# A decoder block on eight cores: the hi-hi and hi-lo products joined into one product per step, in two halves of a PSUM bank

## The diff under test

The operands' hi and lo parts are already side by side in memory (x), or are now viewed so (the ring of weights). For `vv`, one product of 512 columns multiplies x_hi with w_hi and w_lo of both heads, w_lo's result in the first half of the bank and w_hi's in the second; the third product, x_lo x w_hi, adds to the first half. For u, z_a, z_b and the gates, on cores with exactly two tiles, w_hi meets x_hi and x_lo of both tiles in one product, and w_lo x x_hi adds to the second half. The evacuation then sums the two halves: ScalarE copies one half out (for `vv` with the scale), VectorE adds the other; for u, z and the gates a further VectorE multiplication by 1/rms follows.

```diff
+        self.halved = ("u", "za", "zb", "ga", "gb") if self.n == 2 * P else ()
...
     def after(j):                      # ScalarE
+        if kind == "vv":
+            act.wait_ge(s.job_done, j + 1)
...
+            act.activation(m.v[:, 2 * tile * P:2 * (tile + 1) * P], m.job_bank[j][:, 0:2 * P], ACT.Copy,
+                           scale=m.root[:, tile:tile + 1]).then_inc(s.v_half_done, 1)
+        if kind in plan.halved:
+            act.wait_ge(s.job_done, j + 1)
...
+            act.activation(place, m.job_bank[j][:, 2 * P:4 * P], ACT.Copy).then_inc(s.low_copied, 1)
...
     def evacuate(j):                   # VectorE
-            ins = dve.tensor_scalar(m.v[:, 2 * tile * P:2 * (tile + 1) * P], bank[:, 0:2 * P], m.root[:, tile:tile + 1], None, ALU.mult)
+            place = m.v[:, 2 * tile * P:2 * (tile + 1) * P]
+            dve.wait_ge(s.v_half_done, plan.v_halves[j])
+            ins = dve.scalar_tensor_tensor(place, bank[:, 2 * P:4 * P], m.root[:, tile:tile + 1], place, ALU.mult, ALU.add)
...
+            if kind in plan.halved:
+                dve.wait_ge(s.low_copied, plan.halves_of[j])
+                dve.tensor_tensor(by_tile(place), own_ps, by_tile(place), ALU.add).then_inc(s.halves_added, 1)
+                dve.wait_ge(s.halves_added, plan.halves_of[j])
+                own_ps = by_tile(place)
             ins = dve.tensor_tensor(by_tile(place), own_ps, own_rstd, ALU.mult)
...
     def multiply(j, part):             # TensorE
-                pe.matmul(by_tile(out), x_hi, hi, start=start, stop=False)
-                pe.matmul(by_tile(out), x_hi, lo, start=False, stop=False)
-                ins = pe.matmul(by_tile(out), x_lo, hi, start=False, stop=stop)
+                halves = m.job_bank[j].rearrange("p (h s c) -> p h s c", h=2, s=2)
+                if stop:
+                    pe.matmul(halves[:, 0], x_lo, m.ring_hi[:, pair, k], start=False, stop=False)
+                ins = pe.matmul(halves, x_hi, m.ring_both[:, :, pair, k], start=start, stop=stop)
+                if not stop:
+                    pe.matmul(halves[:, 0], x_lo, m.ring_hi[:, pair, k], start=False, stop=False)
...
+                if kind in plan.halved:
+                    halves = m.job_bank[j].rearrange("p (h t c) -> p h t c", h=2, t=2)
+                    if stop:
+                        pe.matmul(halves[:, 1], w_lo, hi, start=False, stop=False)
+                    ins = pe.matmul(halves, w_hi, m.x_both[:, :, k, plan.own], start=start, stop=stop)
+                    if not stop:
+                        pe.matmul(halves[:, 1], w_lo, hi, start=False, stop=False)
```

More of the change, by code:

```diff
@@ L357, in count @@
         self.late_w = self.job_w("u", 0)
+        self.v_halves = {j: n + 1 for n, j in enumerate(e[1] for e in self.events if e[0] == "evac" and self.jobs[e[1]][0] == "vv")}
+        self.halves_of = {j: n + 1 for n, j in enumerate(e[1] for e in self.events if e[0] == "evac" and self.jobs[e[1]][0] in self.halved)}
         self.last_x_job = max(j for j, (kind, _, _, _) in enumerate(self.jobs) if kind in ("k", "q", "v", "vv"))
@@ L533, in __init__ @@
         x = words("x", 2 * keys * KT * P, dt=F32R).rearrange("p (t h k c) -> p h k t c", h=2, k=KT, c=P)
-        self.x_hi_all, self.x_lo_all = x[:, 0], x[:, 1]
+        self.x_both, self.x_hi_all, self.x_lo_all = x, x[:, 0], x[:, 1]
         self.x_hi, self.x_lo = self.x_hi_all[:, :, 0:tiles], self.x_lo_all[:, :, 0:tiles]
[L536 to L539, removed]
+        assert all(plan.at["w_hi0"] == plan.at["raw0"] + FIRST_WEIGHTS * KT * P for plan in plans)
+        raw = words("raw", FIRST_WEIGHTS * KT * P, "raw0").rearrange(by_k, s=FIRST_WEIGHTS, k=KT)
+        self.ring_both = words("w", 2 * FIRST_WEIGHTS * KT * P, "raw0", F32R).rearrange(
+            "p (h s k c) -> p h s k c", h=2, s=FIRST_WEIGHTS, k=KT)
+        self.ring_hi = self.ring_both[:, 1]
+        self.weights, self.w_lo, self.w_hi = ([x[:, i] for i in range(FIRST_WEIGHTS)]
+                                              for x in (raw, self.ring_both[:, 0], self.ring_hi))
         self.sum = words("first_sum", CHUNK_K * CW)
@@ L558, in __init__ @@
         self.x_hi, self.x_lo = (x[:, :, 0:keys] for x in (first.x_hi_all, first.x_lo_all))
+        self.x_both = first.x_both
         self.rstd_flat = words("rstd", keys * P)
@@ L564, in __init__ @@
         late = range(early, len(plan.raw_late) if plan.split_own else early)
-        self.ring_hi, self.ring_lo = first.ring_hi, first.ring_lo
+        self.ring_hi, self.ring_both = first.ring_hi, first.ring_both
         self.w_hi, self.w_lo = (ring[:early] + [words(f"{x}{i}", KT * P, by_k, F32R, k=KT) for i in late]
@@ L656, in __init__ @@
         self.gelu_done = sem("gelu_done")
+        self.low_copied, self.halves_added = sem("low_copied"), sem("halves_added")
+        self.v_half_done = sem("v_half_done")
         self.v_read = sem("v_read")
@@ L887, in after @@
     def after(j):
-        kind, i, _, _ = plan.jobs[j]
+        kind, i, _, run = plan.jobs[j]
         slot = m.slot
+        if kind == "vv":
+            tile = run[0]
+            act.wait_ge(s.job_done, j + 1)
+            if i == 0:
+                act.wait_ge(s.root_x_done, 1 + sum(b <= tile for _, b in plan.runs))
+            elif tile + 1 == plan.keys:
+                act.wait_ge(s.pv_done, 2 * i * nb)
+            act.activation(m.v[:, 2 * tile * P:2 * (tile + 1) * P], m.job_bank[j][:, 0:2 * P], ACT.Copy,
+                           scale=m.root[:, tile:tile + 1]).then_inc(s.v_half_done, 1)
+        if kind in plan.halved:
+            act.wait_ge(s.job_done, j + 1)
+            if kind == "zb":
+                act.wait_ge(s.gated, i + 1)
+            elif kind == "ga":
+                act.wait_ge(s.gated, KT + i + 1)
+            place = slot[{"u": "u", "za": "m", "zb": "m", "ga": "mh", "gb": "o"}[kind]][:, i]
+            act.activation(place, m.job_bank[j][:, 2 * P:4 * P], ACT.Copy).then_inc(s.low_copied, 1)
         if kind == "u":
@@ L1114, in evacuate @@
             tile = run[0]
-            if i and tile + 1 == plan.keys:
-                dve.wait_ge(s.pv_done, 2 * i * nb)
-            ins = dve.tensor_scalar(m.v[:, 2 * tile * P:2 * (tile + 1) * P], bank[:, 0:2 * P], m.root[:, tile:tile + 1], None, ALU.mult)
+            place = m.v[:, 2 * tile * P:2 * (tile + 1) * P]
+            dve.wait_ge(s.v_half_done, plan.v_halves[j])
+            ins = dve.scalar_tensor_tensor(place, bank[:, 2 * P:4 * P], m.root[:, tile:tile + 1], place, ALU.mult, ALU.add)
         elif kind in "kv":
@@ L1364, in multiply @@
                 pair = slice(plan.slot_of[w] - 1, plan.slot_of[w] + 1)
-                hi, lo = (x[:, pair, k] for x in (m.ring_hi, m.ring_lo))
                 x_hi, x_lo = (x[:, k, run[0]] for x in (m.x_hi, m.x_lo))
-                pe.matmul(by_tile(out), x_hi, hi, start=start, stop=False)
-                pe.matmul(by_tile(out), x_hi, lo, start=False, stop=False)
-                ins = pe.matmul(by_tile(out), x_lo, hi, start=False, stop=stop)
+                halves = m.job_bank[j].rearrange("p (h s c) -> p h s c", h=2, s=2)
[4 more added lines that the diff above has]
+                    pe.matmul(halves[:, 0], x_lo, m.ring_hi[:, pair, k], start=False, stop=False)
             elif split:
@@ L1377, in multiply @@
                     hi, lo, place = m.x_hi[:, k, tiles], m.x_lo[:, k, tiles], by_tile(out)
-                pe.matmul(place, w_hi, hi, start=start, stop=False)
-                pe.matmul(place, w_hi, lo, start=False, stop=False)
-                ins = pe.matmul(place, w_lo, hi, start=False, stop=stop)
+                if kind in plan.halved:
[5 more added lines that the diff above has]
+                        pe.matmul(halves[:, 1], w_lo, hi, start=False, stop=False)
+                else:
+                    pe.matmul(place, w_hi, hi, start=start, stop=False)
+                    pe.matmul(place, w_hi, lo, start=False, stop=False)
+                    ins = pe.matmul(place, w_lo, hi, start=False, stop=stop)
             else:
```

## The computation

```python
h = rms_norm(x, norm_in)
u_a, v_a, z_a, q_b, k_b, v_b, z_b, gate_a, gate_b = split(h @ w_in)       # each 2048 x 1024
y_a = gelu(u_a) * (tril(w_s) @ rms_norm(gelu(v_a), norm_v) + b_s) * silu(z_a)   # chunks of 128
y_b = stick_breaking_attention(q_b, k_b, v_b) * silu(z_b)                  # 8 heads of 128, causal
merged = sigmoid(gate_a) * (y_a @ w_o_gmlp) + sigmoid(gate_b) * (y_b @ w_o_sb)
return rms_norm(x + merged @ w_out, norm_final)
```

## Baseline

| what | value |
|---|---|
| time, median of 3 runs | 656.69 us |
| the profiled execution's own time | 655.67 us |
| span of its slowest core, core 2 | 653.9 us |
| spans of cores 0 to 7 | 643.4, 614.3, 653.9, 636.3, 639.5, 618.8, 608.4, 641.0 us |
| core 2, TensorE products busy | 643.2 us (98%) |
| core 2, TensorE weight loads busy | 588.7 us (90%) |
| core 2, VectorE, ScalarE, GpSimd busy | 45%, 31%, 23% |
| core 2, chain that ended last | TensorE 95% |
| core 2, weight load of lines 1367 to 1369 | 193 ns each |
| core 2, plain fp32 product with 512 columns (line 1419) | 593 ns each |

### One profiled run, no edit

The page is one execution under the profiler, slowest core; times in us unless marked ns, Lnnn a source line. Parts: engine busy times, 40 slices in busy tenths (PEclk is TensorE's granted clock), DMA queues, the critical chain, the costliest instruction groups (busy, mean ns, idle before and its releaser), DMA issues.

```text
span 653.9 us, 10338 instructions; the slowest of 8 cores (608.4 to 653.9 us)
## 1 busy us (share of the span) xinstructions
PE 643.2 (98%) x4346; PEld 588.7 (90%) x4346; DVE 292.7 (45%) x473; ACT 201.5 (31%) x310; POOL 147.7 (23%) x140
## 2 busy tenths in 40 slices
PE   8999999999999999999999999999999999999995
PEld 4889897797999987999988899999899999999984
DVE  3768353634223214222223242276356666556652
ACT  5625203303101103100202120065473555444422
POOL 0000016525211303230211410010048990000000
PEclk9899999999999999999999999998989889898899
DMA  7640013000100101100101100195544444554541
GB/s 227 230 129 1 1 65 128 1 34 34 65 1 1 65 1 64 65 1 2 65 1 64 33 33 1 49 325 166 189 156 148 170 180 167 184 170 161 183 170 65
DMA packets 18518, 62.08 MB, mean 95 GB/s; under 512 B 2082, under 2 KB 3106, under 8 KB 18466
## 3 DMA queue, kind: packets, MB, share of 16 engines
q1 hardware_dynamic: 18178, 60.84, 27.0%
q10 hardware_dynamic: 288, 0.52, 0.2%
HBM read 60.31 MB, written 1.05 MB: 94 GB/s over the span
## 4 chain that ended last, share of the span: by engine, by line
PE 95%; DMA 2%; issue 1%; ACT 1%; POOL 1%; DVE 0%; SPq 0%; POOLq 0%; ACTq 0%
PE bank L1378 18%; PE bank L1379 17%; PE bank L1380 17%; PE bank L1367 8%; PE bank L1368 8%; PE bank L1369 8%; PE bank L1444 4%; PE bank L1419 4%; PE bank L1427 2%; DMA first_x_raw<-x_parts 1%; PE bank L1312 1%; PE bank L1314 1%; PE bank L1313 1%; PE bank L1340 1%; PE bank L1339 1%
## 5 line engine op out<-in xcount | busy, mean ns | idle before, releaser
L1378 PE MATMUL bank<-first_x_r,first_w_hi_r 128*128 128x256 f32 (+1 forms) x480 | 167.8, 350 | 2.5 <-POOL first_w_lo_r L968 1.6
L1380 PE MATMUL bank<-first_x_r,first_w_lo_r 128*128 128x256 f32 (+1 forms) x480 | 158.8, 331 | 0.0
L1379 PE MATMUL bank<-first_x_r,first_w_hi_r 128*128 128x256 f32 (+1 forms) x480 | 158.7, 331 | 0.0
L1367 PE MATMUL bank<-first_w_hi_r,first_x_r 128*128 128x256 f32 x448 | 134.2, 299 | 0.0
L1368 PE MATMUL bank<-first_w_lo_r,first_x_r 128*128 128x256 f32 x448 | 127.1, 284 | 0.0
L1369 PE MATMUL bank<-first_w_hi_r,first_x_r 128*128 128x256 f32 x448 | 127.1, 284 | 0.0
L1378 PEld LDWEIGHTS bank<-first_x_r,first_w_hi_r 128*128 128x128 f32 x480 | 94.0, 196 | 13.5 <-issue 5.6
L1379 PEld LDWEIGHTS bank<-first_x_r,first_w_hi_r 128*128 128x128 f32 x480 | 94.1, 196 | 10.4 <-issue 3.8
L1380 PEld LDWEIGHTS bank<-first_x_r,first_w_lo_r 128*128 128x128 f32 x480 | 93.9, 196 | 7.9
L884 ACT ACTIVATE core_a<-bank 128x512 f32<-128x512 f32 (+2 forms) x40 | 19.6, 491 | 254.6 <-PE bank L1419 254.6
L1368 PEld LDWEIGHTS bank<-first_w_lo_r,first_x_r 128*128 128x128 f32 x448 | 86.5, 193 | 3.8 <-issue 3.7
(11 more groups left out here) (153 smaller groups left out, 985.1 us busy)
## 6 DMA issues: line engine op xcount, KB each, us to landing
first_raw<-w_all SPq DMA_DIRECT2D x56, 512.0 KB, 3.3
core_raw<-w_all SPq DMA_DIRECT2D x36, 512.0 KB, 3.3
core_x_raw<-x_parts SPq DMA_DIRECT2D x8, 512.0 KB, 8.9
first_x_raw<-x_parts SPq DMA_DIRECT2D x4, 512.0 KB, 9.7
first_raw<-w_first SPq DMA_DIRECT2D x4, 512.0 KB, 11.4
core_x_raw<-x_parts SPq DMA_DIRECT2D x4, 256.0 KB, 3.3
core_u<-x_rows SPq DMA_DIRECT2D x2, 512.0 KB, 5.9
core_w_s<-w_s SPq DMA_DIRECT2D x1, 512.0 KB, 7.0
```

The costliest lines, as they stand in the source:

```text
L1367: pe.matmul(by_tile(out), x_hi, hi, start=start, stop=False)
L1378: pe.matmul(place, w_hi, hi, start=start, stop=False)
L1379: pe.matmul(place, w_hi, lo, start=False, stop=False)
L1380: ins = pe.matmul(place, w_lo, hi, start=False, stop=stop)
```

## Measured

Change in run time: +0.77%.

The changed kernel takes 660.89 us (median of 6 runs, 659.71 to 661.8) against 656.08 us for the kernel before in the same rounds: a ratio of 1.0077, 95% interval 1.0046 to 1.0108. It is slower by 0.8%. The profiled execution took 660.56 us; core 2 still ends last.

A forecast was written before the change was run, and what follows sets the result against it. TensorE was taken to bound core 2, falling from 654 to about 508 us (85 us from V, 61 us from the rest); core 0 then ends last at 643.4 us, plus 1.8 us gives 645 us, range 639 to 650 us.

The forecast's parts named there:

- 190 ns were forecast: Core 2's k steps: three products (867 ns) become one of 512 and one of 256 columns (677 ns), about 190 ns less.
- What a product costs there is its pitch: TensorE on core 2: 256 columns cost 284 to 299 ns, 512 cost 393 ns; some 185 ns paid whatever the columns.
- The loads are hardly hidden: TensorE on core 2: the 185 ns per product is close to a weight load's 193 ns, so loads hardly overlap products.
- the 61 us for u, z and the gates: Core 2's 320 steps for u, z and the gates: another 61 us saved, beside 85 us for V.
- I expect few new waits: Evacuation: added ScalarE copies and VectorE sums go to engines 31% and 45% busy, three banks take turns; few new waits.
- That core 0 stays: Core 0 holds one head at a time and one tile; its products do not change, so it stays at 643.4 us.
- the metric is the slowest core: Whole kernel: core 0 would end last, so of some 145 us saved on core 2 only about 11 us show.
- That core 7 would fall by 49 us: Core 7: 256 steps at 190 ns save 49 us, from 641 to about 592 us.
- That the evacuation of V needs no wait: V's evacuation on ScalarE and VectorE: three banks take turns, so few new waits were expected; no size given.
- The stated way to a slower kernel: Joined 512-column product takes 593 ns: core 2 loses 10 ns in 768 steps, about 664 us; 0.03 for slower by over 1%.

## Afterwards

### Why the prediction was wrong

The prediction was 645 us, faster by 1.8%; the kernel became slower, 660.89 against 656.08 us. Two steps failed. The joined products save some 10 ns a step where 190 ns were forecast, so there was almost nothing to gain, and the longer evacuation of u, z and the gates makes TensorE wait, which costs more than that gain: 12.8 against 6.1 us on core 2.

**The step that failed.** "What a product costs there is its pitch. A product with 256 columns takes 284 to 299 ns, one with 512 columns 393 ns", and from it 185 ns for each product whatever its columns. The figures are durations of single products, and products overlap; taking the mean time for the distance between starts was the error, and the description of the profile ahead of the prediction makes it too. In the trace of the kernel before, products of 256 columns listed with 0.28 us start every 0.12 us. The page before had the contradiction in it: the six costliest TensorE groups of core 2 add up to 167.8 + 158.8 + 158.7 + 134.2 + 127.1 + 127.1 = 873.7 us in a span of 653.9 us. "The loads are hardly hidden" falls with it: each weight load is listed with 193 ns, and yet products with a load of their own start every 118 to 120 ns. (A slip in the sum made no difference: the 61 us for u, z and the gates are 320 x 190 ns, while the prediction's own 879 - 677 = 202 ns give 65 us.)

**What a product does cost.** With one of the three V products of 256 columns left out, core 2 fell by 48.4 us, 108 ns for each of 448 products. The cost goes with the columns: 0.12 us between starts for 256, 0.23 us for 512. Joining keeps all 768 columns of a step, so there was little to gain: 0.345 us for a joined step against 0.36 us. With the joined products for V alone core 2 went from 642.4 to 638.7 us, 8.5 ns a step where 190 ns were forecast. This is the main cause of the missing gain.

The Trainium skill's "TensorE: Matmul & The Clock Gate", section "Single matmul latency", keeps the latency of a single bf16 product, (398 + N) / 2.4 ns at full clock, apart from the gap between products; that is an estimate of 272 ns for 256 columns and 379 ns for 512. The fp32r products here are listed with 284 and 393 ns and start 118 and 229 ns apart, so the listed time is close to that latency and not to the cost. The Trainium skill's "Perfetto Trace Analysis", section "Identifying the Most-Contended Engine", says that the busy share of matmuls is a poor measure of how near TensorE is to its limit, because matmuls are pipelined; the trace agrees in that the share was 98% before with 4346 products and 98% after with 3578 products of the same columns, and so told nothing of the cost of one.

**The evacuation.** "I expect few new waits" was wrong, and this is why the change is slower rather than level. For u, z and the gates one VectorE operation per job became a copy, a sum and a product, and the bank is given free only after the third. The busy shares of 31% and 45% quoted for it are means over the span; in the stretch of z VectorE also splits weights and makes lo parts, in order. With the joined products for u, z and the gates alone, core 2 took 652.4 us against 642.4 us before, and TensorE waited 6.4 us for z. With all products joined but these jobs evacuated by a single operation, which leaves one half of the bank out, core 2 took 636.3 us (one execution), against 649.1 us for the full change at nearly the same clock: the longer evacuation costs 12.8 us, more than all joined products gain (6.1 us). Of the 12.8 us, 8.4 us are seen as idle time of TensorE between 440 and 560 us (8.8 us with the full change, 0.36 us with the single operation). Idle time counts too little, as a product is still listed as busy when its successor could have started. An estimate from the starts, of all that they lie further apart than 0.23 us behind 512 columns and 0.12 us behind 256 in that stretch (only where it is more than 0.05 us), gives 12.5 us with the full change and 1.4 us with the single operation: 11.1 of the 12.8 us, the lower clock of the last 40 us (0.96) included. Some 2 us are not resolved.

Moving the copy from ScalarE to VectorE left the kernel where it was (651.62 against 650.87 us): a wait of 1.91 us, before which VectorE had stood idle for ScalarE's copy, shrank to 0.16 us, and others grew. So ScalarE's link takes part in single waits, but moving the copy away from it recovers nothing. What part of the loss VectorE's weight splits have is read from the timeline and was not tested.

**The clock.** The two kernels were compared twice. In the first comparison core 2's granted clock between 480 and 560 us was 0.91 and 0.93 before the change and 0.91 and 0.90 after it, TensorE idled for 0.51 + 5.14 = 5.65 us between 440 and 560 us after it, and core 2's span grew by 4.9 us. In the second, beside the experiments, the clock after was 1.00 and 0.96, with 8.8 us of idling, and the span grew by 6.7 us. So the loss does not need a low clock.

**The other steps.** That core 0 stays (643.4 to 641.8 us) and that the metric is the slowest core was right, but it never mattered, as core 2 did not fall. That core 7 would fall by 49 us failed with the price of a product: it went from 641.0 to 640.4 us. That the evacuation of V needs no wait was right: V alone gained at both clocks. The stated way to a slower kernel, a joined product at the plain fp32 product's 593 ns, gave 664 us, close to what came by luck: the joined product is listed with 416 to 424 ns and takes 0.23 us from start to start.

### What to carry to other kernels

Where instructions overlap, as TensorE's products do here, price one by the distance between starts in the timeline, and check that the groups' busy times add up to no more than the span before using a mean as a cost. Joining products saves only what is paid per product, here some 10 ns, while the columns stay; if the join splits the sum over two parts of a bank, the extra operations before the bank is free must fit in the busiest stretch of the engines that do them, and a mean over the span does not say whether they do.

### What was not expected of the hardware

Weight loads overlap one another, not only products: in the kernel before, core 2's 4346 loads are listed with 195 ns on average, 849 us in sum, in 588.7 us of busy time. And 256 columns cost 118 to 120 ns between starts where 512 cost 229 ns, so that two products of 256 cost only some 10 ns more than one of 512.
